# The S5 scan stage of a two-layer diffusion step: the scan chain moved to a PSUM bank of VectorE's own, weights turned in two halves, ScalarE's copies issued ahead of its waits

## The chip, the cores and the metric

One Trainium2 chip, the same program on its 8 cores. Each core computes a window of 192 tokens (six windows of the 1024 sample tokens, two of the 256 prompt tokens), and no core waits for another. The metric is the device time in microseconds (us) of the slowest core, as the median of several runs.

## The reference, cut to what matters

A layer normalises its tokens, projects them, runs two branches side by side (a gated delta rule, eight heads, and S5, a diagonal complex state space model of 64 groups with 64 states each, in both directions), merges them, and ends in a SwiGLU block. The S5 branch of one direction:

```python
lam = lax.complex(a_re, a_im)
a_bar = jnp.exp(lam * dt)
b_bar = ((a_bar - 1.0) / lam)[..., None] * lax.complex(b_re, b_im)
bu = einsum('blgp,gnp->blgn', u, b_bar)
bu = bu.at[:, pos].add(a_bar * h0)
_, hs = lax.associative_scan(_scan_combine, (a_bar, bu), reverse=reverse, axis=1)
y = einsum('blgn,gpn->blgp', real(hs), c_re) - einsum('blgn,gpn->blgp', imag(hs), c_im)
```

## The kernel before, in words

The program has four stages, one after the other with a barrier of the core's engines between them: the input, the heads of the delta rule, `phase_s5`, and `phase_tail` (the output products and the SwiGLU block). The change lies in `phase_s5` alone.

`phase_s5` takes the 64 groups in 16 blocks of four (`NB`, `GB`). For a block it keeps the 8 rows (two directions by four groups) of 128 state partitions side by side (`DG` is 8). Eight neighbouring tokens (`L5`) are one chunk, so that the core's window is 24 chunks (`NCW`), and the 7 slots of context before or behind it 112 chunks. The complex recurrence over chunks is rotated into a real one: each chunk's input is multiplied by a cosine and a sine, the two halves of the partitions (real and imaginary parts) are swapped, a real scan with the decay `r8` runs along the chunks, and the result is rotated back.

Every engine has its own hand-written order, and semaphores tie them. Block b in the loops:

- **TensorE** (lines 1861 to 1962). `chunk_inputs(b + 1)` (L1887) multiplies the turned weights `w1` with the inputs of the next block into `x`, four PSUM banks of which there is one copy; it waits for ScalarE's copy of the weights (`s_w`) and until VectorE has read `x` of block b (`s_gt`). Then `turn_outputs(b - 2)` (L1919), `kernel_rows(b + 1)` (L1872, waits for GpSimd's `cc`), `turn_weights(b + 2)` (L1863: eight 128x128 transposes into `turned`, two PSUM banks), `outputs(b - 1)` (L1903), and matrix-vector products of the modulation (L300) until the next block.
- **VectorE** (lines 2048 to 2152) runs the chain of the block. From `x` it makes the products and sums of the context slots (L2104 to L2107), then `g_in` (`gd`) and `g_tmp` (`gt`), the rotated inputs (L2113, L2115). It finishes the states of block b - 1 (`states`, L2065: `pq` plus `p_swapped`), and prepares the weights of block b + 2 (`input_tables`: L1718 twice, L2057). Then the slot states (L2122, L2125), the swapped half added to `g_in` (L2127), the edge (L2129), `join(b)` (L2078), `take_outputs(b - 2)` (L2072, waits for `turn_outputs`), the first position of `g_in` (L2134), the scan `g_scan` from `g_in` and `scan_decay` (L2138), and two products `pq` (L2141). `gd`, `gs` and `pq` lie in SBUF.
- **ScalarE** (lines 1963 to 2046) swaps halves of partitions for VectorE (L1980 and L1981: `slot_swapped`, `g_swapped`, `edge_swapped`, `p_swapped`), copies the turned weights to SBUF (`weights`, L1969, 1024 columns), fills the decays (L2027), and copies the output rows (`output_rows`, L1988). In block b `own_inputs(b + 1)` and `weights(b + 1)` stand behind the wait for VectorE's slot sums (`s_sums`), and `output_rows(b - 1)` behind the wait for `pq` (`s_pq`).
- **GpSimd** (lines 1810 to 1859) runs up to three blocks ahead: `scaled_weights` (L1824 to L1830, six products on SBUF tensors), `input_weights` of the imaginary part (L1718, two), and `output_weights` (`cc`, L1845, four of 576 columns), which waits until TensorE's `outputs` have freed a slot of its ring of three.
- **SyncE** issues the loads. `toeplitz(b + 1)` waits for VectorE's `join(b + 1)`, stores the kernel rows, waits until they have landed, loads them back in Toeplitz form; behind it in the queue come the loads of the next weights, of the record tables (L1730 to L1732, ring of five) and of the inputs.

Before the loop the gates (16 tiles of a projection, `gates`) run on TensorE, ScalarE and VectorE, and the weights of the first two blocks are turned between them.

Of the kernel before, what the change touches and what calls it, by code (L numbers as in the profile page):

```python
# [20 lines left out]
P = 128  # L21
# [33 lines left out]
GB = 4  # L55
# [1593 lines left out]
def phase_s5(K):  # L1649
    nc = K.nc  # L1650
    with ExitStack() as st:
# [18 lines left out]
        gd, gs = f("g_in", [P, DG, POS5]), f("g_scan", [P, DG, POS5])  # L1670
        decay = f("scan_decay", [P, DG, POS5])
        pq, psw = f("pq", [P, 2, DG, NCW]), f("p_swapped", [P, DG, NCW])
# [7 lines left out]
        turned = bank[:, 5:7, :].rearrange("p b (g c) -> p (b g) c", c=P)  # L1680
# [31 lines left out]
        with nc.Block() as block:  # L1712
# [149 lines left out]
            def _(pe):  # L1862
                def turn_weights(b):  # L1863

                    pe.wait_ge(s_wre, b + 1)
                    if b:
                        pe.wait_ge(s_w, b)
                    for n in range(DG):
                        mm = pe.transpose(turned[:, n, :], flat(wt[0][:, n, :, :]), K.ident[:, :])
                    mm.then_inc(s_turned, 1)  # L1870
# [16 lines left out]
                def chunk_inputs(b):  # L1887
# [3 lines left out]
                    pe.wait_ge(s_w, b + 1)  # L1891
# [40 lines left out]
                turn_weights(0)  # L1932
# [4 lines left out]
                turn_weights(1)  # L1937
# [6 lines left out]
                for b in range(NB):  # L1944
# [6 lines left out]
                    if b + 2 < NB:  # L1951
                        turn_weights(b + 2)
                    if b:
                        outputs(b - 1)
                        if b + 1 < NB:
                            pe.wait_ge(s_ytc, b)
# [7 lines left out]
            def _(act):  # L1964
                def weights(b):
                    act.wait_ge(s_turned, b + 1)
                    if b >= 2:
                        act.wait_ge(s_x, b - 1)
                    act.activation(w1[:, b % 2, :, :], turned, ACT.Copy).then_inc(s_w, 1)  # L1969
# [46 lines left out]
                weights(0)  # L2016
                gates(5, 10)
                act.wait_ge(s_d, 32)
                own_inputs(0)
                gates(10, GATES)  # L2020
                for b in range(NB):
# [5 lines left out]
                    act.activation(split(decay[:, :, 1:]), field("r8", b).to_broadcast([P, 2, GB, NCW]), ACT.Copy).then_inc(s_decay, 1)  # L2027
                    act.wait_ge(s_sums, b + 1)
                    swap(swapped[:, :, :], sums[:, :, :, 1]).then_inc(s_swapped, 1)
                    if b + 1 < NB:  # L2030
                        own_inputs(b + 1)
                        weights(b + 1)
# [7 lines left out]
                    act.wait_ge(s_pq, b + 1)  # L2040
                    swap(psw[:, :, :], pq[:, 1, :, :], 1.0).then_inc(s_psw, 1)
                    if b:
                        output_rows(b - 1)
                output_rows(NB - 1)
# [4 lines left out]
            def _(dve):  # L2049
                def input_tables(b):  # L2050
                    dve.wait_ge(s_bs, b + 1)
                    if b:
                        dve.wait_ge(s_turned, b)
# [481 lines left out]
```

## Time and profile before

| | us |
|---|---|
| runs | 1393.24 median (1393.17 to 1404.37), 3 runs |
| profiled execution | 1402.92 |
| its span (slowest core, core 1) | 1401.4 |
| spans of the eight cores | 1378.7 to 1401.4 |
| mean granted TensorE clock of core 1 | 0.845 |
| busy over the span: TensorE, VectorE, ScalarE, GpSimd | 1063.7, 878.3, 585.0, 423.5 |

Times in the profile are us from the start of the span, on core 1. In a timeline a row is a start, a duration, the engine (PE is TensorE, PEld its weight loads, DVE VectorE, ACT ScalarE, POOL GpSimd, SPq SyncE's queue), the line, what it writes and reads, the count of merged instructions, and in brackets how long the engine sat idle before it and what ended that.

### The profile page before, as it was taken

The numbers are of one execution on the slowest core, as the hardware profiler recorded it, in microseconds if no ns is written. First come the engines' busy times: TensorE is split into PE (matmuls) and PEld (weight loads), VectorE is DVE, ScalarE is ACT, GpSimd is POOL, SyncE is SP. The second block draws the span as 40 slices with busy tenths as digits, with TensorE's granted clock in tenths as the row PEclk, the third lists the DMA queues.
The fourth block names the chain that finished last, engine by engine and source line by source line (L and its number), as shares of the span: only waits on it lengthen the run. The fifth ranks groups of instructions, "written<-read, shape, count | busy, mean of one in ns | idle before, by whom it ended". The sixth has DMA issues, their size and how long they took to land. (4 is left out here: it accounts for less than half of the span.)

```text
span 1401.4 us, 32096 instructions; the slowest of 8 cores (1378.7 to 1401.4 us)
## 1 busy us (share of the span) xinstructions
PE 1063.7 (76%) x11338; PEld 866.4 (62%) x11338; DVE 878.3 (63%) x1996; ACT 585.0 (42%) x1274; POOL 423.5 (30%) x531
## 2 busy tenths in 40 slices
PE   3603988887787788787999867866767667789997
PEld 1202676566556566566656647856656556679996
DVE  5884767566675657465523314669898836657764
ACT  3252354433724364433623313423343327466654
POOL 1593234032141414033142314356666410000000
PEclk9755999789989999789999978757767768889999
DMA  8704130001110020002042236745555436848874
GB/s 255 249 7 159 33 99 17 18 16 53 39 33 17 31 61 17 17 16 70 27 99 52 53 92 175 220 119 142 151 157 143 119 49 215 305 145 251 263 234 150
DMA packets 91117, 152.92 MB, mean 109 GB/s; under 512 B 24400, under 2 KB 60640, under 8 KB 90832
## 3 DMA queue, kind: packets, MB, share of 16 engines
q1 hardware_dynamic: 73408, 144.20, 34.3%
q10 hardware_dynamic: 16896, 5.24, 1.8%
q0 software_dynamic: 656, 1.42, 0.6%
q8 instruction: 94, 1.54, 0.5%
q14 instruction: 63, 0.52, 0.1%
HBM read 136.91 MB, written 13.93 MB: 108 GB/s over the span
## 5 line engine op out<-in xcount | busy, mean ns | idle before, releaser
L284 PE MATMUL bank<-hn,w_pair 128*128 128x396 bf16 (+5 forms) x2112 | 369.8, 326 | 13.2 <-DVE k_ch L1471 6.4
L284 PEld LDWEIGHTS bank<-hn,w_pair 128*128 128x128 bf16 x2112 | 208.4, 103 | 123.5 <-issue 37.6
L260 ACT ACTIVATE w_pair<-w_raw 128x1024 bf16<-128x1024 f32 x156 | 163.2, 1048 | 144.3 <-PE bank L284 27.5
L269 DVE TENSOR_TENSOR w_pair<-w_raw,w_pair 128x1024 bf16<-128x1024 f32 (+1 forms) x113 | 139.9, 1238 | 118.5 <-ACT w_pair L260 117.0
L269 POOL TENSOR_TENSOR w_pair<-w_raw,w_pair 128x1024 bf16<-128x1024 f32 x43 | 91.5, 2129 | 327.1 <-ACT w_pair L260 326.4
L284 PE MATMUL tail_bank<-hn,w_pair 128*128 128x192 bf16 x1056 | 91.4, 250 | 5.0 <-DVE hn L2365 4.0
L284 PEld LDWEIGHTS tail_bank<-hn,w_pair 128*128 128x128 bf16 x1056 | 88.9, 99 | 7.7 <-issue 7.3
L1896 PE MATMUL s_banks<-u_block,w 128*128 128x137 f32 x256 | 60.4, 425 | 41.6 <-ACT w L1969 39.6
L1471 DVE SCALAR_TENSOR_TENSOR k_ch<-bank,conv_w_t,k_ch 128x128 f32<-128x128 f32 (+1 forms) x256 | 76.5, 354 | 18.7 <-ACT k_ch L1302 12.6
L1471 DVE SCALAR_TENSOR_TENSOR v_ch<-bank,conv_w_t,v_ch 128x128 f32<-128x128 f32 (+1 forms) x256 | 76.9, 353 | 13.1 <-ACT v_ch L1302 6.0
L1406 ACT ACTIVATE u<-bank 128x128 f32<-128x128 f32 x88 | 21.9, 279 | 150.1 <-PE bank L1239 149.4
L1896 PEld LDWEIGHTS s_banks<-u_block,w 128*128 128x128 f32 x256 | 56.5, 320 | 42.5 <-issue 42.5
L1845 POOL TENSOR_TENSOR cc<-c_signed,s_records 128x576 f32<-128x576 f32 x64 | 75.7, 1214 | 23.3 <-PE s_banks L1916 23.3
L300 PE MATMUL s_banks<-cond_silu,ada_raw 128*128 128x1 f32 x384 | 54.0, 272 | 25.8 <-ACT y_rows L1988 17.7
L300 PEld LDWEIGHTS s_banks<-cond_silu,ada_raw 128*128 128x128 f32 x384 | 53.1, 223 | 29.6 <-issue 29.6
L284 PE MATMUL s_banks<-hn,w_pair 128*128 128x192 bf16 x384 | 39.2, 271 | 17.0 <-PEq L219 12.7
L1591 DVE SCALAR_TENSOR_TENSOR state_chain<-state_chain,carry,bank 128x128 f32<-128x128 f32 x72 | 22.1, 344 | 43.0 <-PE bank L1257 42.7
L284 PEld LDWEIGHTS s_banks<-hn,w_pair 128*128 128x128 bf16 x384 | 37.4, 108 | 18.4 <-issue 17.5
L1223 PE MATMUL bank<-state_chain,k_ch 128*128 128x128 f32 x112 | 21.0, 315 | 35.6 <-DVEq L1568 35.6
L284 PE MATMUL tail_bank<-acts,w_pair 128*128 128x192 bf16 x528 | 45.1, 246 | 2.9 <-DVE w_pair L269 2.6
L284 PEld LDWEIGHTS tail_bank<-acts,w_pair 128*128 128x128 bf16 x528 | 43.1, 98 | 4.8 <-issue 4.5
L1223 PEld LDWEIGHTS bank<-state_chain,k_ch 128*128 128x128 f32 x112 | 16.7, 211 | 43.5 <-issue 43.2
(390 smaller groups left out, 2179.9 us busy)
## 6 DMA issues: line engine op xcount, KB each, us to landing
w_raw<-in_w_gu SPq DMA_DIRECT2D x44, 512.0 KB, 4.8
w_raw<-in_w_qkvz SPq DMA_DIRECT2D x32, 512.0 KB, 4.5
ada_raw<-in_w_ada SPq DMA_DIRECT2D x24, 512.0 KB, 5.6
ada_raw<-in_w_ada_rows SPq DMA_DIRECT2D x16, 512.0 KB, 5.6
w_raw<-in_w_down SPq DMA_DIRECT2D x16, 512.0 KB, 4.9
u_block<-scratch_u SPq DMA_DIRECT2D x16, 320.0 KB, 5.1
x_t<-in_x SPq DMA_DIRECT2D x8, 560.0 KB, 16.2
scratch_u<-k_ch ACTq DMA_DIRECT2D x16, 272.0 KB, 3.8
```

Source lines behind the costliest of these rows:

```text
L260: act.activation(K.w_pair[:, q % PAIRS, 0, 0:kt, :], K.w_raw[:, q % RAW, 0:kt, :], ACT.Copy).then_inc(K.w_high, 1)
L269: eng.tensor_tensor(K.w_pair[:, q % PAIRS, 1, 0:kt, :], K.w_raw[:, q % RAW, 0:kt, :], K.w_pair[:, q % PAIRS, 0, 0:kt, :], ALU.subtract).th ...
L284: mm = pe.matmul(out, K.w_pair[:, q % PAIRS, w, k, :], x(a, k), start=begin and i == 0, stop=end and i == n - 1)
L300: mm = pe.matmul(out, raw[:, n % raw.shape[1], k, :], K.cond[:, k, 0:1], start=k == 0, stop=k == KT - 1)
L1223: pe.matmul(bank[:, c, 0:C], unit(k_ch[:, par, a], un, k_rev[:, a]), state_of(c, j), start=True, stop=True).then_inc(s.ks, 1)
L1406: act.activation(u[:, c, :], bank[:, c, C:2 * C], ACT.Copy).then_inc(s.u, 1)
L1471: o = dve.scalar_tensor_tensor(out=dst, in0=src, scalar=col, in1=dst, op0=ALU.mult, op1=ALU.add)
L1591: o = dve.scalar_tensor_tensor(out=sv, in0=sv, scalar=K.carry[:, un, PAIR * g + a:PAIR * g + a + 1], in1=bank[:, c, 2 * C:3 * C], op0=ALU. ...
L1845: o = pool.tensor_tensor(dst[:, rows, :, :], csign[:, b % 2, i, rows, :].unsqueeze(2).to_broadcast(sh), powers.unsqueeze(3).to_broadcast(s ...
L1896: mm = pe.matmul(x[:, d, g, :], w1[:, b % 2, n, :], u[:, b % U_RING, g, X_FROM[d]:X_FROM[d] + X5], start=True, stop=True)
```

## The change

- The scan chain's tensors `gd` (now input and output of the scan, in place) and the real half `p_re` of the products move to PSUM bank 6; `gs` and `pq` go, and the imaginary half `p_im` stays in SBUF, where ScalarE swaps it.
- Bank 6 was the second half of `turned`; only VectorE touches it now. The weights are turned in two halves of four rows through bank 5, with a copy of ScalarE's between them (`turn_weights(b, half)`, `weights(b, half)`); `s_w` and `s_turned` count halves.
- TensorE turns the first half of block b + 2 ahead of `outputs(b - 1)` and the second behind it.
- ScalarE issues `own_inputs(b + 1)` and the second half `weights(b + 1, 1)` ahead of its wait for `s_sums`, the first half `weights(b + 2, 0)` behind the edge swap, and `output_rows(b - 1)` ahead of its wait for `s_pq`. Before the loop the halves (0, 0) and (0, 1) are turned and copied back to back, and half (1, 0) is copied after gate 9 of 16.

```diff
-        gd, gs = f("g_in", [P, DG, POS5]), f("g_scan", [P, DG, POS5])
-        pq, psw = f("pq", [P, 2, DG, NCW]), f("p_swapped", [P, DG, NCW])
+        p_im, psw = f("p_im", [P, DG, NCW]), f("p_swapped", [P, DG, NCW])
...
-        turned = bank[:, 5:7, :].rearrange("p b (g c) -> p (b g) c", c=P)
+        turned = bank[:, 5, :].rearrange("p (g c) -> p g c", c=P)
+        gd = bank[:, 6, 0:DG * POS5].rearrange("p (n c) -> p n c", c=POS5)
+        p_re = bank[:, 6, 256:256 + DG * NCW].rearrange("p (n c) -> p n c", c=NCW)
...
-                def turn_weights(b):
+                def turn_weights(b, half):
                     pe.wait_ge(s_wre, b + 1)
-                    if b:
-                        pe.wait_ge(s_w, b)
-                    for n in range(DG):
-                        mm = pe.transpose(turned[:, n, :], flat(wt[0][:, n, :, :]), K.ident[:, :])
+                    if b or half:
+                        pe.wait_ge(s_w, 2 * b + half)
+                    for n in range(GB):
+                        mm = pe.transpose(turned[:, n, :], flat(wt[0][:, half * GB + n, :, :]), K.ident[:, :])
...
-                turn_weights(0)
+                turn_weights(0, 0)
+                turn_weights(0, 1)
...
-                turn_weights(1)
+                turn_weights(1, 0)
+                turn_weights(1, 1)
...
                     if b + 2 < NB:
-                        turn_weights(b + 2)
+                        turn_weights(b + 2, 0)
                     if b:
                         outputs(b - 1)
+                    if b + 2 < NB:
+                        turn_weights(b + 2, 1)
...
-                weights(0)
+                weights(0, 0)
+                weights(0, 1)
                 gates(5, 10)
                 act.wait_ge(s_d, 32)
                 own_inputs(0)
+                weights(1, 0)
                 gates(10, GATES)
...
+                    if b + 1 < NB:
+                        own_inputs(b + 1)
+                        weights(b + 1, 1)
                     act.wait_ge(s_sums, b + 1)
                     swap(swapped[:, :, :], sums[:, :, :, 1]).then_inc(s_swapped, 1)
-                    if b + 1 < NB:
-                        own_inputs(b + 1)
-                        weights(b + 1)
...
-                    act.wait_ge(s_pq, b + 1)
-                    swap(psw[:, :, :], pq[:, 1, :, :], 1.0).then_inc(s_psw, 1)
+                    if b + 2 < NB:
+                        weights(b + 2, 0)
                     if b:
                         output_rows(b - 1)
+                    act.wait_ge(s_pq, b + 1)
+                    swap(psw[:, :, :], p_im[:, :, :], 1.0).then_inc(s_psw, 1)
...
-                        last = dve.tensor_tensor(h[:, rows, :], pq[:, 0, rows, :][:, :, order], psw[:, rows, :][:, :, order], ALU.add)
+                        last = dve.tensor_tensor(h[:, rows, :], p_re[:, rows, :][:, :, order], psw[:, rows, :][:, :, order], ALU.add)
...
-                    dve.tensor_tensor_scan(line(gs), line(decay), line(gd), 0.0, ALU.mult, ALU.add)
+                    dve.tensor_tensor_scan(line(gd), line(decay), line(gd), 0.0, ALU.mult, ALU.add)
...
-                        o = dve.tensor_tensor(split(pq[:, i, :, :]), split(gs[:, :, 0:NCW]), field(("cos", "sin")[i], b)[:, :, :, 0:NCW], ALU.mult)
+                        o = dve.tensor_tensor(split((p_re, p_im)[i][:, :, :]), split(gd[:, :, 0:NCW]), field(("cos", "sin")[i], b)[:, :, :, 0:NCW], ALU.mult)
```

## Rows read from the trace of the kernel before

**Rows 1.** Busy us in a stretch: PE, PEld, DVE, ACT, POOL; PEclk, DMA, GB/s.

```profile
957.00:1101.00 144.00, 102.32 (x1171) 92.84 (x1171) 129.34 (x283) 51.68 (x160) 94.17 (x121) 0.74 0.56 150
```

**Rows 2.** Waits of VectorE, 900 to 1134 us: total us, times, longest.

```profile
DVE y_block L2072 <- PE s_banks L1922: 12.9, 12, 2.8
...
DVE g_in L2134 <- ACT edge_swapped L1981: 1.1, 3, 0.5
...
DVE g_in L2127 <- ACT g_swapped L1981: 0.8, 1, 0.8
```

**Rows 3.** Groups by line, VectorE, 900 to 1134 us: busy us, mean ns, idle before.

```profile
L2141 DVE TENSOR_TENSOR pq<-g_scan,s_records 128x192 f32<-128x192 f32 x32 | 16.1, 541 | 1.9
L2138 DVE TENSOR_TENSOR_SCAN g_scan<-scan_decay,g_in 128x200 f32<-128x200 f32 x16 | 15.1, 944 | 2.3
...
L2065 DVE TENSOR_TENSOR h_block<-pq,p_swapped 128x96 f32<-128x96 f32 x30 | 8.2, 314 | 0.0
...
L2127 DVE TENSOR_TENSOR g_in<-g_in,g_swapped 128x192 f32<-128x192 f32 x16 | 7.2, 448 | 0.8 <-ACT g_swapped L1981 0.8
```

**Rows 4.** Single lines of VectorE: ns least/median/most, first and last start.

```profile
L2138 DVE TENSOR_TENSOR_SCAN g_scan<-scan_decay,g_in x16: 574/1062/1284, 911.5 to 1131.7; 128x200 f32<-128x200 f32 x16
...
L2141 DVE TENSOR_TENSOR pq<-g_scan,s_records x32: 346/358/1318, 912.2 to 1132.8; 128x192 f32<-128x192 f32 x32
...
L2127 DVE TENSOR_TENSOR g_in<-g_in,g_swapped x16: 346/360/571, 909.8 to 1130.1; 128x192 f32<-128x192 f32 x16
...
L2065 DVE TENSOR_TENSOR h_block<-pq,p_swapped x32: 244/253/1212, 920.5 to 1134.4; 128x96 f32<-128x96 f32 x32
...
L2113 DVE TENSOR_TENSOR g_in<-s_banks,s_records x32: 247/248/251, 906.0 to 1128.7; 128x96 f32<-128x96 f32 x32
...
L2104 DVE TENSOR_TENSOR ctx_products<-s_banks,s_records x64: 607/615/626, 901.7 to 1125.6; 128x448 f32<-128x448 f32 x64
...
L2125 DVE TENSOR_TENSOR h_products<-slot_states,s_records x32: 218/294/1201, 909.6 to 1129.8; 128x64 f32<-128x64 f32 x32
```

**Rows 5.** Timeline of two blocks, all engines, 964 to 989 us.

```profile
964.68 0.48 DVE L2078 SCALAR_TENSOR_TENSOR k_rows<-strip_eye,s_skip,k_rows 128x16 f32<-128x16 f32 x1
...
965.37 2.08 POOL L1718 TENSOR_TENSOR wt_im<-b_scaled,s_records 128x512 f32<-128x512 f32 x2 [0.24 <-issue]
...
966.61 1.27 DVE L2138 TENSOR_TENSOR_SCAN g_scan<-scan_decay,g_in 128x200 f32<-128x200 f32 x1
...
972.27 0.58 SPq L1732 DMA_DIRECT2D s_records<-scratch_t  x1
...
973.92 0.25 DVE L2115 TENSOR_TENSOR g_tmp<-s_banks,s_records 128x96 f32<-128x96 f32 x1
...
974.41 1.00 ACT L1969 ACTIVATE w<-s_banks 128x1024 f32<-128x1024 f32 x1
974.42 1.29 DVE L1718 TENSOR_TENSOR wt_re<-b_scaled,s_records 128x512 f32<-128x512 f32 x2
...
975.67 3.47 PE L1896 MATMUL s_banks<-u_block,w 128*128 128x137 f32 x16 [3.57 <-ACT w L1969]
...
977.13 0.40 POOL L1824 TENSOR_TENSOR b_scaled<-bc_block,s_records 128x128 f32<-128x128 f32 x1 [3.63 <-DVE wt_re L2057]
...
982.77 4.54 POOL L1845 TENSOR_TENSOR cc<-c_signed,s_records 128x576 f32<-128x576 f32 x4 [0.28 <-PE s_banks L1916]
...
988.24 1.29 DVE L1718 TENSOR_TENSOR wt_re<-b_scaled,s_records 128x512 f32<-128x512 f32 x2
```

**Rows 6.** Timeline of the second block, 929 to 936 us.

```profile
929.57 5.50 POOL L1845 TENSOR_TENSOR cc<-c_signed,s_records 128x576 f32<-128x576 f32 x4
...
932.98 2.18 DVE L2125 TENSOR_TENSOR h_products<-slot_states,s_records 128x64 f32<-128x64 f32 x2
```

**Rows 7.** Timeline before the loop, 863 to 866 us.

```profile
863.12 1.95 PE L1869 MATMUL s_banks<-ident,wt_re 128*128 128x128 f32 x8
...
865.17 1.03 ACT L1969 ACTIVATE w<-s_banks 128x1024 f32<-128x1024 f32 x1 [5.24 <-PE s_banks L1869]
```

More of the change, by code:

```diff
@@ L1890, in chunk_inputs @@
                     pe.wait_ge(s_first, b + 1)
-                    pe.wait_ge(s_w, b + 1)
+                    pe.wait_ge(s_w, 2 * b + 2)
                     if b:
@@ L1951, in _ @@
                     if b + 2 < NB:
-                        turn_weights(b + 2)
+                        turn_weights(b + 2, 0)
                     if b:
                         outputs(b - 1)
+                    if b + 2 < NB:
+                        turn_weights(b + 2, 1)
+                    if b:
                         if b + 1 < NB:
@@ L1964, in _, with weights @@
             def _(act):
-                def weights(b):
-                    act.wait_ge(s_turned, b + 1)
+                def weights(b, half):
+                    act.wait_ge(s_turned, 2 * b + half + 1)
                     if b >= 2:
                         act.wait_ge(s_x, b - 1)
-                    act.activation(w1[:, b % 2, :, :], turned, ACT.Copy).then_inc(s_w, 1)
+                    act.activation(w1[:, b % 2, half * GB:half * GB + GB, :], turned, ACT.Copy).then_inc(s_w, 1)
                 def rows(b):
@@ L2052, in input_tables @@
                     if b:
-                        dve.wait_ge(s_turned, b)
+                        dve.wait_ge(s_turned, 2 * b)
                     input_weights(dve, b, 0)
```

## The prediction, made before the change was run

> **What bounds the kernel now.** I read the stretches first. The loop over blocks runs from about 901 to 1134 us; its middle stretch of 144 us holds ten blocks, 14.4 us each, and VectorE is busy for 129.3 of them (90%), TensorE for 102, GpSimd for 94, ScalarE for 52 [rows 1]. So a block lasts as long as VectorE's list of work in it, plus the little that VectorE waits. Its waits come next: the only large one is the output copy L2072 behind TensorE's `turn_outputs`, 12.9 us in 12 blocks; the wait for the edge swap shows three times, 0.37 us on average [rows 2]. Then the groups by line beside the least duration of the same line: VectorE's work is in places much longer than it need be. The scan takes 944 ns on average and 574 at the least, the products `pq` 541 and 346 [rows 3, 4]. The timeline says when: the scan of 1.27 us at 966.61 lies on GpSimd's `wt_im` of 965.37 to 967.45 [rows 5]. An instruction of VectorE with one input in PSUM does not show this: L2104 stays between 607 and 626 ns in all 64 cases, L2113 between 247 and 251, though GpSimd is busy in two thirds of the stretch [rows 1, 4]. So two SBUF inputs of VectorE collide with GpSimd's reads, and one does not.
>
> The next stage begins behind a barrier of the core's engines once the loop has ended, so I count a microsecond saved in the loop as one at the end. The profiled execution took 1402.92 us for a span of 1401.4; the median of the runs is 9.7 us lower. The sum is a difference, and I take it off both.
>
> **The change, part by part.** *The chain in PSUM.* Four lines lose their second SBUF input: the scan (decay from SBUF, `gd` from PSUM), `pq`, L2127 and `states` L2065. L2134, which adds two SBUF tensors, keeps both, and only writes to PSUM. Mean less undisturbed duration, times count: scan 16 x (944 - 574) = 5.9 us; `pq` 32 x (541 - 358) = 5.9 (the median, as the longer of the pair is 0.36 undisturbed); L2127 16 x (448 - 360) = 1.4; L2065 30 x (314 - 253) = 1.8 [rows 3, 4]. Sum 15.0 us, all on VectorE's list.
>
> What a PSUM operand costs by itself no row shows for a scan or for a write by VectorE. The nearest are L2113, which reads PSUM (248 ns for 96 columns), and L2065, which reads SBUF (244 for the same 96) [rows 4]: 4 ns dearer. Nine instructions a block touch the new bank, 144 in all, so 0.6 us; I take nothing. The ends: 96 columns leave some 150 ns of L2113 that do not depend on the columns (L2104 has 352 columns more and takes 367 ns more); were that part doubled, the change would lose 144 x 0.15 = 21 us, and were it to vanish, win as much. Both are far from the row, and I keep them as ends with little weight.
>
> The Trainium skill, VectorE: DVE Perf Modes, section on the TRN2 errata, speaks against the change: its table has 58 cycles of fixed cost for SBUF to SBUF and 120 for a PSUM source, so 65 ns more at 0.96 GHz. By it the six instructions of a block that newly read PSUM would give back an estimated 6 us. The two rows just read differ by 4 ns, so the trace doesn't bear it out.
>
> *The weights ahead of the wait.* VectorE has read `x` at 974.17 (the row of 973.92), but TensorE's next `chunk_inputs` starts at 975.67, released by ScalarE's copy of 974.41 to 975.41, which itself stands behind the wait for the sums [rows 5]. With both halves copied before that wait, `chunk_inputs` starts at the reading of `x`, 1.5 us earlier, and `turn_outputs` behind it too. Without the longest, the waits of L2072 sum to 10.1 us in 11 blocks, 0.92 each: shorter than that, so they go. What is late next is the edge swap, at 0.37 us [rows 2], which the output copy hides today. Saved: 11 x (0.92 - 0.37) = 6.1 us. In the block of the longest wait (2.8, and 0.8 for `g_swapped`) VectorE gains the 1.5 us. Sum 7.6.
>
> *Two halves.* Eight transposes stay eight, the copy of 1.00 us becomes two that sum to little more, on an engine that is a third busy: nothing inside the loop. Before the loop it costs. TensorE turned the first weights in 1.95 us and went on to the next gates while ScalarE copied for 1.03 [rows 7]. Now the second half waits for the copy of the first, half of 1.03 if it goes by columns and all of it at most, plus the hand-over of 0.1 us that the two rows show. TensorE idles 0.6 to 1.1 us; I take 0.9. Half (1, 0) and (1, 1) do the same once more, but there the next gate waits for weights still being loaded, so I take 0 of up to 1.1.
>
> *ScalarE's order.* The copy of the output rows now stands ahead of the swap of `p_im`, so this swap waits for TensorE's `outputs(b - 1)`. They end at 982.5, when `cc` is released, 8.3 us behind the reading of `x` at 974.17 [rows 5]; the swap is wanted by `states` of the next block, some 13 us behind it. Its two halves and the row copy are three instructions with fewer columns than the copy of 1.00 us; I take 0.8 each, an estimate on the high side. Hidden, with some 2 us to spare.
>
> *What comes late next.* GpSimd. Its round begins when the record tables land: the loads are issued behind `join`, which ended at 965.16; the last went out at 972.27, GpSimd began at 977.13 and ended `cc` at 987.32, 22.2 us behind that join. VectorE's `wt_re` two blocks on began at 988.24, 0.92 us later [rows 5]. It has two SBUF inputs, and is undisturbed only because `cc` is over by then. Most of GpSimd's round hangs on the join, so if blocks shrink by d, `wt_re` comes 2d closer. These blocks are 13.82 long (974.42 to 988.24); the savings of 22.6 us over 14 blocks leave 14.4 - 1.6 = 12.8, so d is 1.02, and the two would overlap by 1.12 us. A wait of x lengthens the blocks too: x = 1.12 - 2x, so 0.37 us a block, 4.5 over twelve blocks. Bounds: nothing, and one whole instruction of GpSimd for each `wt_re`: where `cc` did run beside such a pair, the two of L2125 took 2.18 us instead of 2 x 0.29, 0.8 more each [rows 4, 6], so 1.6 a block and 19 us.
>
> Sum: 15.0 + 7.6 - 0.9 - 4.5 = 17.2 us. The profiled execution would come to 1385.7, the median to **1376.0**.
>
> **The rivals.** *No collision behind it.* If GpSimd, which VectorE now holds up less, keeps ahead of `wt_re`, the 4.5 stay: 21.7 us, 1371.5. For it: GpSimd is idle for a third of the stretch [rows 1]. Against: what it waits for is the tables, not time.
>
> *The collisions move.* GpSimd reads as much as before, and VectorE's other pairs of SBUF inputs (L1718, L2057, L2122, L2125, L2134) and the copy L2105 stay. If half of the 15.0 us reappears there, 9.7 are left: 1383.5. For it: an instruction that no longer waits brings the next one to GpSimd's sooner. Against: behind the scan and `pq` come L2104, in PSUM, and a reduction with a single input.
>
> *Dearer PSUM reads.* If the six instructions of a block that newly read PSUM pay half of the 150 ns that do not depend on columns once more, 96 x 0.075 = 7.2 us are given back: 1383.2. For it: none of the four lines has yet read PSUM. Against: the pair L2113 and L2065 [rows 4]. The section of the Trainium skill named above would have it so, at 65 ns.
>
> *Slower: the swap of `p_im` too late.* Place: ScalarE, behind the row copy; VectorE then stands at `states` in every block. It decides when `outputs` end later than 12.8 - 3 x 0.8 = 10.4 us behind the reading of `x`, 2.1 us later than today, and what could push them is `kernel_rows` waiting for a `cc` that has slipped as above. Were they 4.5 us later, VectorE would lose 2.4 us in each of 13 blocks, 31 us against 21.7 won: 1402.7. Against: `cc` would have to slip more than its room today. Nor does the change fail to do what it says: after it only VectorE touches bank 6, and none of the four lines has two SBUF inputs.
>
> **How the numbers follow.** Forecast 0.48 (its own range 1370 to 1381), no collision 0.14, collisions move 0.20, dearer PSUM reads 0.09, the far end of PSUM writes (1397) 0.04, late swap 0.05. A measurement of this kernel can tell about 1%, 13.9 us, from no change. Below 1379.3 lie 0.44 of the forecast's 0.48, the 0.14, and 0.04 of the others: faster 0.62. Slower by more than 1% is the worse part of the last two: 0.05. Same: 0.33. The range reaches down to 1366 (no collision, and less left on L2125 and L2134) and up to 1390, past the moved collisions and the dearer reads.
>
> **What would show it.** Right: in the changed profile the scan's most is near its least (574 ns, by up to 0.1), `pq` and L2065 likewise; `chunk_inputs` waits for VectorE's `g_tmp`, not for ScalarE's `w`; L2072 no longer waits in the middle blocks and L2134 waits 0.3 to 0.4 us for the edge swap; `wt_re` shows some durations above 0.69 us while `cc` runs; a block is 12.8 to 13.2 us. Wrong: a scan whose least is above 0.7 us (PSUM dearer), the sum of L1718, L2057, L2122, L2125, L2134 and L2105 up by 7 us (collisions moved), VectorE waiting for `p_swapped` at L2065 (swap late), or GpSimd waiting for nothing any more.

## The result, and the profile after

The changed kernel takes 1382.58 us (median of 8 runs), the kernel before 1394.95 in the same series: ratio 0.9913, 95% interval [0.9884, 0.9941], so 12.1 us won, with 8 to 16 in the interval. This ratio, like all below, is of the fast runs alone (one of the 8 took 1445.73 us, with one half of its cores at a lower granted clock), and is not the quotient of the two medians. The forecast was 17.2 us and 1376.0. The profiled execution took 1382.25 us against the forecast 1385.7, but part of that is not the change: another execution of the kernel before took 1392.0 us where the profiled one took 1402.9 (first experiment). The page's head, and the same middle stretch of the loop as in [rows 1], with the same columns:

```profile
span 1380.7 us, 32174 instructions; the slowest of 8 cores (1363.4 to 1380.7 us)
```

```profile
957.00:1101.00 144.00, 114.34 (x1275) 100.56 (x1275) 134.83 (x311) 58.13 (x186) 103.19 (x127) 0.76 0.60 163
```

More instructions pass in the same 144 us (311 of VectorE's where there were 283), and VectorE is fuller than before, 134.8 us of 144 against 129.3. So blocks are shorter, but VectorE's time in one, by the block lengths below some 12.9 us before and 12.3 now, did not fall as the removed work says. Its groups by line, 880 to 1140 us (busy us, mean ns, idle before), answer to [rows 3]; tiles in the new bank show as `s_banks`:

```profile
L1719 DVE TENSOR_TENSOR wt_re<-b_scaled,s_records 128x512 f32<-128x512 f32 x28 | 26.8, 996 | 4.0 <-POOLq L1832 4.0
L2067 DVE TENSOR_TENSOR wt_re<-wt_re,wt_im 128x1024 f32<-128x1024 f32 x14 | 21.2, 1514 | 2.0 <-POOL wt_im L1719 1.1
...
L2075 DVE TENSOR_TENSOR h_block<-s_banks,p_swapped 128x96 f32<-128x96 f32 x32 | 6.6, 249 | 2.1 <-ACT p_swapped L1987 2.1
```

The four lines of the chain (L2148, L2151, L2137, L2075) have lost what they had above their least. Least, median and most of single lines, as in [rows 4]:

```profile
L2148 DVE TENSOR_TENSOR_SCAN s_banks<-scan_decay,s_banks x16: 578/579/579, 915.1 to 1113.1; 128x200 f32<-128x200 f32 x16
...
L2151 DVE TENSOR_TENSOR s_banks<-s_banks,s_records x16: 366/366/367, 915.8 to 1113.8; 128x192 f32<-128x192 f32 x16
...
L2137 DVE TENSOR_TENSOR s_banks<-s_banks,g_swapped x16: 352/359/367, 913.5 to 1111.5; 128x192 f32<-128x192 f32 x16
...
L2075 DVE TENSOR_TENSOR h_block<-s_banks,p_swapped x32: 248/248/257, 921.5 to 1116.8; 128x96 f32<-128x96 f32 x32
...
L2123 DVE TENSOR_TENSOR s_banks<-s_banks,s_records x32: 255/256/258, 909.6 to 1110.1; 128x96 f32<-128x96 f32 x32
...
L1719 DVE TENSOR_TENSOR wt_re<-b_scaled,s_records x28: 677/754/1658, 910.4 to 1088.9; 128x512 f32<-128x512 f32 x28
...
L2115 DVE COPY slot_states<-h x16: 165/400/1069, 907.4 to 1107.5; 128x8 f32<-128x8 f32 x16
```

The scan is 578 to 579 ns in all 16 blocks, where it went from 574 to 1284 [rows 4]. The weights have gone the other way: `wt_re` has a mean of 996 ns and a least of 677 (before, an undisturbed pair takes 1.29 us at 974.42 [rows 5]). The waits of the loop, 880 to 1140 us (total us, times, longest), beside [rows 2]:

```profile
PE s_banks L1897 <- DVE g_tmp L2125: 31.1, 14, 4.0
...
DVE y_block L2082 <- PE s_banks L1923: 6.8, 4, 4.0
...
DVE s_banks L2144 <- ACT edge_swapped L1987: 3.6, 11, 0.5
...
DVE h_block L2075 <- ACT p_swapped L1987: 2.1, 1, 2.1
```

`chunk_inputs` (L1897) now waits for VectorE's reading of `x`, no longer for ScalarE's copy; the output copy L2082 waits in 4 blocks and not in 12; the edge swap is late next, 0.33 us each. All this the prediction names. What it has too small is here, one block in single rows of the timeline:

```profile
955.13 1.16 POOL L1846 TENSOR_TENSOR cc<-c_signed,s_records 128x576 f32<-128x576 f32 x1
955.61 1.23 DVE L1719 TENSOR_TENSOR wt_re<-b_scaled,s_records 128x512 f32<-128x512 f32 x1
956.25 1.62 POOL L1846 TENSOR_TENSOR cc<-c_signed,s_records 128x576 f32<-128x576 f32 x1
956.76 1.65 DVE L1719 TENSOR_TENSOR wt_re<-b_scaled,s_records 128x512 f32<-128x512 f32 x1
957.83 1.60 POOL L1846 TENSOR_TENSOR cc<-c_signed,s_records 128x576 f32<-128x576 f32 x1
958.48 2.03 DVE L2067 TENSOR_TENSOR wt_re<-wt_re,wt_im 128x1024 f32<-128x1024 f32 x1
```

Read the ends, start plus duration, in turn: 956.29, 956.84, 957.87, 958.41, 959.43, 960.51. They alternate between the engines, and the time from one end to the next (0.55 for a `wt_re`, 1.03 for a `cc`) is a little less than one instruction takes undisturbed; so I read the rest of its duration as waiting for the other engine. Both pay: a `wt_re` of 0.68 us takes 1.65, and the four products of `cc`, 4.54 us at 982.77 [rows 5], take 6.41 here, as the same timeline merges them:

```profile
955.13 6.41 POOL L1846 TENSOR_TENSOR cc<-c_signed,s_records 128x576 f32<-128x576 f32 x4
```

The Trainium skill, SBUF — State Buffer, section "Who interferes with whom", says that a VectorE instruction with two SBUF inputs contends with one of GpSimd that reads SBUF, and that one with at most one SBUF input does not, outside the 2-port perf modes. The same page, section "SBUF: two separate sides", says that whichever starts first has the shared pair of ports for the whole instruction. The flat 579 ns of the scan and these rows agree. The copy L2115, with one SBUF input, does not stay flat (165 to 1069 ns); the prediction counted it with the lines that collide, though it says that one input does not.

**Where the time went, by stage.** The program's stages, from the trace of all eight cores (mean us; the loop from its first context products to the last `join`, cut in two at the slot sums of block 2, so that what is called the first three blocks ends there and the later blocks begin there):

```
                     heads  ahead of loop  blocks 0-2  later blocks  to the tail   tail
before               832.8           64.1        36.9         187.9         14.6  253.3
before, once more    832.1           62.9        35.5         188.6         14.4  250.7
changed              831.8           66.3        35.1         171.9         14.5  252.2
```

The loop gives 17.4 us (224.5, the mean of two, to 207.0). The stage ahead of it takes back 2.8. Between the two executions of one kernel the heads differ by 0.7 us and the tail by 2.6, so nothing is read from them.

**Where it went inside a block.** From the slot sums of block 2 to those of block 13, eleven blocks, mean of eight cores, us per block; before is the mean of its two executions:

```
                                         before  changed
length of a block                         14.38    13.10
chain: scan, p_re and p_im, L2137, L2075   3.48     2.15   -1.33
waits of output copy and edge swap         0.80     0.26   -0.54
wt_re, its sum L2067, copy L2115           3.18     4.27   +1.09
sums and products of slots, edge sum       1.51     1.02   -0.49
```

Summed over the whole loop the four differences are -15.9, -7.0, +12.6 and -5.4 us.

### The profile page after: what moved, and what is told of

Read it like the earlier page. It is cut to its first block and busy times, and to the rows that moved or that the text cites. A ratio compares the mean times of both kernels' runs of the same rounds, so it can differ in the third digit from the quotient of the medians.

```text
span 1380.7 us, 32174 instructions; the slowest of 8 cores (1363.4 to 1380.7 us)
## 1 busy us (share of the span) xinstructions
PE 1063.2 (77%) x11338; PEld 860.0 (62%) x11338; DVE 867.3 (63%) x1996; ACT 586.1 (42%) x1290; POOL 424.7 (31%) x531
## 5 line engine op out<-in xcount | busy, mean ns | idle before, releaser
L284 PE MATMUL bank<-hn,w_pair 128*128 128x396 bf16 (+5 forms) x2112 | 371.7, 327 | 13.3 <-DVE k_ch L1471 6.5
L1846 POOL TENSOR_TENSOR cc<-c_signed,s_records 128x576 f32<-128x576 f32 x64 | 83.5, 1336 | 8.6 <-PE s_banks L1917 8.6
L1471 DVE SCALAR_TENSOR_TENSOR v_ch<-bank,conv_w_t,v_ch 128x128 f32<-128x128 f32 (+1 forms) x256 | 76.9, 353 | 13.1 <-ACT v_ch L1302 5.9
L1897 PE MATMUL s_banks<-u_block,w 128*128 128x137 f32 x256 | 59.1, 418 | 33.0 <-DVE g_tmp L2125 31.1
L1897 PEld LDWEIGHTS s_banks<-u_block,w 128*128 128x128 f32 x256 | 55.0, 312 | 34.0 <-issue 34.0
L284 PE MATMUL s_banks<-hn,w_pair 128*128 128x192 bf16 x384 | 39.8, 274 | 17.3 <-PEq L219 12.3
L300 PEld LDWEIGHTS s_banks<-cond_silu,ada_raw 128*128 128x128 f32 x384 | 46.4, 199 | 9.5 <-issue 9.5
L300 PE MATMUL s_banks<-cond_silu,ada_raw 128*128 128x1 f32 x384 | 47.2, 254 | 6.4 <-DMA ada_raw<-in_w_ada 4.4
```

Source lines behind the costliest of these rows:

```text
L284: mm = pe.matmul(out, K.w_pair[:, q % PAIRS, w, k, :], x(a, k), start=begin and i == 0, stop=end and i == n - 1)
L300: mm = pe.matmul(out, raw[:, n % raw.shape[1], k, :], K.cond[:, k, 0:1], start=k == 0, stop=k == KT - 1)
L1471: o = dve.scalar_tensor_tensor(out=dst, in0=src, scalar=col, in1=dst, op0=ALU.mult, op1=ALU.add)
L1846: o = pool.tensor_tensor(dst[:, rows, :, :], csign[:, b % 2, i, rows, :].unsqueeze(2).to_broadcast(sh), powers.unsqueeze(3).to_broadcast(s ...
L1897: mm = pe.matmul(x[:, d, g, :], w1[:, b % 2, n, :], u[:, b % U_RING, g, X_FROM[d]:X_FROM[d] + X5], start=True, stop=True)
```

## The experiments

Each kernel is timed beside the kernel before, and the ratio to it is given with its 95% interval. Edits are to the changed kernel, but for the first.

**The kernel before, once more.** No edit.

> The kernel before once more, unchanged, for a second profile. The changed kernel's loop over blocks is 17.8 us shorter than before in the two profiles at hand (mean over the eight cores, from the first slot products to the last join), but the timed difference is 12.4 us. Theory: the profiled execution of before was 9.7 us above the median of its runs, and part of the difference of the profiles is that. Then the loop here is shorter than 224.8 us in the mean, or the stages ahead of it and behind it are. Rival: the loop is 224 to 226 us here too and the stages around it are as they were; then some 2 us of the gain are lost ahead of the loop (66.3 against 64.1 us) and the rest is the scatter of the slowest core. Ratio to before 1.000 within 0.3%.

Ratio 1.0001 [0.997, 1.0032]. Its loop takes 224.1 us, against 224.8 in the profiled execution of before, and its mean core 5.4 us less (1384.2 against 1389.6), nearly all outside the loop. So the loop's gain is not scatter, and some 5 us of the difference between the two profiles are.

**The chain back in SBUF**, the rest as changed; measured twice, the trace taken from the second.

```diff
-        gd = bank[:, 6, 0:DG * POS5].rearrange("p (n c) -> p n c", c=POS5)
-        p_re = bank[:, 6, 256:256 + DG * NCW].rearrange("p (n c) -> p n c", c=NCW)
+        gd = f("g_in", [P, DG, POS5])
+        p_re = f("p_re", [P, DG, NCW])
```

> The changed kernel with the scan chain back in SBUF (in place, as in the change): the halves and ScalarE's order alone. My theory (the chain's part is 15 us of work on VectorE that collides with GpSimd, the order's part 7.6 us of waits): the scan is again 900 ns or more on average, the output copy no longer waits in the middle blocks, and the kernel is 3 to 7 us faster than before, so 6 to 9 us slower than the changed one. Rival (the order does all of it): as fast as the changed kernel, 12 us below before. Rival (the halves cost more than the order gives): not faster than before.

> The halves and ScalarE's order with the scan chain in SBUF once more, unchanged, to see where the collisions lie without them being told from a disturbed profile. Theory (the chain's collisions are back, but the order has moved GpSimd's work against VectorE's too): a block takes 13.4 to 13.9 us, the scan, its products and the states together are 0.8 to 1.3 us a block longer than in the changed kernel, VectorE's weight products are shorter than there, and the ratio to before is 0.993 to 0.997. Rival (the timed 0.9951 was scatter, and the order alone gives nothing or all): above 0.998, or 0.991.

Ratios 0.9951 [0.9924, 0.9978] and 0.9966 [0.9934, 0.9999]. Groups by line of the second, 880 to 1140 us:

```profile
L1719 DVE TENSOR_TENSOR wt_re<-b_scaled,s_records 128x512 f32<-128x512 f32 x28 | 21.7, 816 | 3.7 <-POOLq L1832 3.7
...
L2075 DVE TENSOR_TENSOR h_block<-p_re,p_swapped 128x96 f32<-128x96 f32 x32 | 15.6, 529 | 2.1 <-ACT p_swapped L1987 2.1
...
L2148 DVE TENSOR_TENSOR_SCAN g_in<-scan_decay,g_in 128x200 f32<-128x200 f32 x16 | 10.8, 673 | 2.3
```

With the order and the halves alone the later blocks take 180.4 us, 7.8 less than before; the chain in PSUM is worth 8.5 more. The collisions now sit on L2075 (529 ns, undisturbed 249), and `wt_re` has fewer (816). GpSimd's round meets whatever stands beside it.

**ScalarE's copies behind its waits**, with the chain in PSUM and the turn in halves kept.

```diff
+                    act.wait_ge(s_sums, b + 1)
+                    swap(swapped[:, :, :], sums[:, :, :, 1]).then_inc(s_swapped, 1)
                     if b + 1 < NB:
                         own_inputs(b + 1)
                         weights(b + 1, 1)
-                    act.wait_ge(s_sums, b + 1)
-                    swap(swapped[:, :, :], sums[:, :, :, 1]).then_inc(s_swapped, 1)
...
-                    if b:
-                        output_rows(b - 1)
                     act.wait_ge(s_pq, b + 1)
                     swap(psw[:, :, :], p_im[:, :, :], 1.0).then_inc(s_psw, 1)
+                    if b:
+                        output_rows(b - 1)
```

> The changed kernel with ScalarE's second half of the weights back behind the wait for the slot sums, and the copy of the output rows back behind the swap of the products: the chain in PSUM alone. My theory: the scan stays at 0.58 us, the chunk inputs start about 1.2 us later behind VectorE's reading of the block before, the output copy waits again, some 0.5 to 1 us in most blocks, and the kernel is 3 to 7 us slower than the changed one, 5 to 9 us faster than before. Rival (the order is worth nothing, since VectorE is held by GpSimd at the weights of the next block all the same): as fast as the changed kernel.

Ratio 0.9918 [0.9889, 0.9948]; later blocks 174.5 us. TensorE waits for the copy again:

```profile
PE s_banks L1897 <- ACT w L1975: 30.7, 13, 3.4
```

yet VectorE loses only 2.6 us in these blocks: it waits 0.34 us a block at the output copy (0.04 when ahead), less at the edge swap. So the chain alone is worth 13.7 us there (188.2 to 174.5), the order alone 7.8, and both 16.3 and not 21.5.

**The tables early.** Are the collisions GpSimd's lateness? The loads of its tables go ahead of SyncE's wait for the kernel rows' store.

```diff
                     sync.dma_start(K.scratch_k[b].rearrange("g p k c -> (g p) k c"), ks[:, :, :]).then_inc(s_kd, 16)
+                    for n in range(3 if b == 0 else b + 4, min(b + 5, NB)):
+                        load_weights(n)
+                        if n > 3:
+                            load_table(n)
...
-                    if b == 0:
-                        load_weights(3)
-                    if b + 4 < NB:
-                        load_weights(b + 4)
-                        load_table(b + 4)
```

> The changed kernel with the loads of the weights and record tables of four blocks ahead issued right behind the store of the kernel rows, ahead of the wait for its landing, instead of behind the Toeplitz loads. Theory (in the changed kernel GpSimd's round starts when the tables land, so its last products lie on VectorE's weights of the next block, which take 2.34 us or more in 9 of 13 blocks instead of 1.37): GpSimd begins its round some 4 us earlier after a join, the weights of VectorE fall back towards 1.4 us, and the kernel is 6 to 10 us faster than the changed one. Rival (GpSimd always lies on something; the collision moves on to other instructions): within 3 us of the changed kernel, with the excess now on other lines. Rival (its round is held by the outputs of TensorE): the products start no earlier behind a block's reading, and nothing changes.

Ratio 0.9913 [0.9889, 0.9936]. The wait for the tables shrinks (rows of GpSimd's waits on core 2, the changed kernel and this one, 880 to 1140 us):

```profile
POOL b_scaled L1825 <- DMA s_records<-scratch_t: 32.2, 9, 5.6
```

```profile
POOL b_scaled L1824 <- DMA s_records<-scratch_t: 5.4, 7, 1.2
```

and the collisions move on: `wt_re` falls from 2.15 to 1.72 us a block, the products of slots rise from 0.47 to 1.20 and the edge sum from 0.26 to 0.59. In one group:

```profile
L2134 DVE TENSOR_TENSOR h_products<-slot_states,s_records 128x64 f32<-128x64 f32 x32 | 16.2, 544 | 1.2
```

544 ns where the changed kernel has 297. A block is 13.59 us, the later blocks 177.5; only the first three blocks gain (30.9 us). The expected 6 to 10 us did not come; the rival, that the collision moves on, did.

**Two banks for the first turns.** The second halves of blocks 0 and 1 go through bank 6, which is still free.

```diff
-        turned = bank[:, 5, :].rearrange("p (g c) -> p g c", c=P)
+        turned = lambda b, half: bank[:, 6 if b < 2 and half else 5, :].rearrange("p (g c) -> p g c", c=P)
...
-                    if b or half:
-                        pe.wait_ge(s_w, 2 * b + half)
+                    if b:
+                        pe.wait_ge(s_w, 2 if b == 1 else 2 * b + half)
...
+                    if b == 0:
+                        dve.wait_ge(s_w, 4)
```

> The changed kernel with the weights of the first two blocks turned without a wait between their halves: the second half goes through bank 6, which the scan chain does not use before the loop. Theory (the halves before the loop cost what the stage ahead of the loop gained: 66.0 us in the three profiles with halves, 63.5 in the two of before, and TensorE idles 0.84 and 0.85 us behind ScalarE's half copies): TensorE goes straight on, the stage takes 63 to 64.5 us in the mean of the cores, and the kernel is 1 to 3 us faster than the changed one, ratio to before 0.989 to 0.991. Rival (the stage's 2.5 us are its scatter from run to run, between 58.9 and 67.6 us on single cores of before): the stage stays at 65 to 66 us and the time at that of the changed kernel.

Timeline of the changed kernel before the loop, as in [rows 7], and below it of this one:

```profile
864.87 1.09 PE L1870 MATMUL s_banks<-ident,wt_re 128*128 128x128 f32 x4
...
866.06 0.60 ACT L1975 ACTIVATE w<-s_banks 128x512 f32<-128x512 f32 x1 [1.86 <-PE s_banks L1870]
...
866.80 1.09 PE L1870 MATMUL s_banks<-ident,wt_re 128*128 128x128 f32 x4 [0.84 <-ACT w L1975]
...
883.44 0.63 PE L1870 MATMUL s_banks<-ident,wt_re 128*128 128x128 f32 x4 [0.85 <-ACT w L1975]
```

```profile
861.79 1.95 PE L1870 MATMUL s_banks<-ident,wt_re 128*128 128x128 f32 x8
...
863.53 1.33 PE L284 MATMUL s_banks<-hn,w_pair 128*128 128x192 bf16 x7
```

The two stalls of 0.84 and 0.85 us are gone. Ratio 0.991 [0.9881, 0.9939]: too small to show in the time. In the stage it shows: over eight kernels here with one bank (the changed one among them) it has a mean of 66.2 us, 65.7 to 66.9; with two banks (this one and two below) 65.0, 64.5 and 63.5; before 64.1 and 62.9.

**The fourth block's loads early.** Its tables and weights' inputs are loaded before the loop, ahead of `load_inputs(2)`.

```diff
                 load_table(3)
+                load_weights(3)
+                load_table(4)
                 load_inputs(2)
...
-                    if b == 0:
-                        load_weights(3)
                     if b + 4 < NB:
                         load_weights(b + 4)
-                        load_table(b + 4)
+                        if b:
+                            load_table(b + 4)
```

> The changed kernel with the loads of the fourth block's weights and the fifth block's tables ahead of the modulation weights instead of behind the first Toeplitz loads. GpSimd idles 27 to 32 us for these weights, and the second block takes 21 us from sums to sums. Issuing all later loads early as well (the run before) made the first three blocks 4.2 us shorter and the later ones 5.6 us longer. Theory (the early part alone keeps the first gain and leaves the later blocks as in the changed kernel): the first three blocks take 25 to 31 us instead of 35.1, the rest 172 us, and the kernel is 4 to 9 us faster than the changed one. Rival (the second block is then held by something else, the tables or the inputs): 0 to 3 us.

Ratio 0.9846 [0.9813, 0.9878]. The first three blocks take 29.9 us and not 35.1, the later ones 172.5. In the changed kernel VectorE waits 4.0 us for the `wt_re` at 925.89 (the idle time of L1719 above); here that group has none:

```profile
L1719 DVE TENSOR_TENSOR wt_re<-b_scaled,s_records 128x512 f32<-128x512 f32 x28 | 27.3, 1016 | 0.0
```

**`cc` in eight instructions** of 288 columns, not four of 576.

```diff
-                            sh = [P, GB, L5 + 1, P_S5]
-                            o = pool.tensor_tensor(dst[:, rows, :, :], ...)
+                            sh = [P, GB // 2, L5 + 1, P_S5]
+                            for n in range(0, GB, 2):
+                                two = slice(d * GB + n, d * GB + n + 2)
+                                o = pool.tensor_tensor(dst[:, two, :, :], ...)
```

> The changed kernel with GpSimd's output weights written by eight instructions of 288 columns instead of four of 576. Theory (an instruction of VectorE with two SBUF inputs waits for the one GpSimd instruction that is under way, so the wait is bounded by its length): the excess of VectorE's weight products while these run falls to about half (L1719 from 2.15 us a block towards 1.75, L2067 from 1.46 towards 1.34), a block is 0.3 to 0.6 us shorter, and the kernel is 3 to 7 us faster than the changed one. Rival (VectorE and GpSimd share the reads in proportion, whatever their instructions' length): the excess stays at 1.0 us a block and the time at that of the changed kernel, or 1 to 2 us above it as GpSimd issues more.

Ratio 0.9882 [0.9827, 0.9937]; later blocks 175.6 us, `wt_re` 2.17 us a block as before. A single collision is shorter (1.13 to 1.18 us for each of the two), but there are more of them:

```profile
957.33 1.18 DVE L1719 TENSOR_TENSOR wt_re<-b_scaled,s_records 128x512 f32<-128x512 f32 x1
957.91 1.13 POOL L1848 TENSOR_TENSOR cc<-c_signed,s_records 128x288 f32<-128x288 f32 x1
958.43 1.16 DVE L1719 TENSOR_TENSOR wt_re<-b_scaled,s_records 128x512 f32<-128x512 f32 x1
```

The forecast that the sum falls missed. The ratio is lower than the changed kernel's, but the two intervals overlap and the loop is no shorter (208.5 us against 207.1).

**A quarter of `cc`.** From the fourth block on three of the four products are left out.

```diff
+                            if b >= CC_RING and (i, d) != (1, 1):
+                                continue
```

> The changed kernel in which GpSimd writes only the last quarter of the output weights from the fourth block on (three of the four products of L1845 before are left out, the other three quarters keep what earlier blocks left). It prices the collision that the change brought. Theory (VectorE's weight products are longer by 0.98 us a block in the changed kernel than before because these products of GpSimd lie on them): L1719 falls back to 1.37 to 1.45 us a block and L2067 to 1.23, a block takes 11.7 to 12.3 us instead of 13.1, and the kernel is 9 to 15 us faster than the changed one. Rival (VectorE's weight products collide with any GpSimd work, and the scaled weights take the place): L1719 stays above 1.8 us and the gain is under 5 us.

Ratio 0.9903 [0.9872, 0.9935]; a block 13.00 us, `wt_re` 2.16. GpSimd's busy time in a block falls from 9.9 to 5.9 us, and GpSimd waits for tables instead:

```profile
POOL b_scaled L1825 <- DMA s_records<-scratch_t: 77.1, 11, 9.6
```

`wt_re` is as long without most of `cc`, so it is not `cc` as such, and a GpSimd with less to do doesn't run ahead: its round hangs on the loads behind `join`. The other lines do gain: the copy L2115 falls from 0.66 to 0.28 us a block, the slots' lines and the edge sum from 1.02 to 0.84. VectorE's waits take most of it back, 0.2 us more at the output copy and the edge swap and 0.2 for the weights.

**Both together:** the tables early and a quarter of `cc` (three of its four products left out).

> The changed kernel with two edits together: the weights and tables of block b + 4 are issued right behind the store of the kernel rows, as in the run with the tables early, and from the fourth block on only the last quarter of `cc` is written, as in the run with a quarter of `cc`; left out are three of the four products of that tile. Theory: a block of about 13 us is held by two things together, GpSimd's `cc` against VectorE's two-input instructions, and behind it the round from the join through the table loads to GpSimd's scaling and on to VectorE's weights; either edit alone leaves the other. With both gone, GpSimd no longer waits for tables (under 15 us in the loop, where the quarter of `cc` alone left 77.1), `wt_re` takes 1.3 to 1.6 us a block, a block takes 11.3 to 12.3 us, and the later blocks of the loop 150 to 163 us instead of 171.9; time 12 to 22 us below the changed kernel. Rival: the block is bound elsewhere, by VectorE's own chain with TensorE and ScalarE; then the block stays at 12.8 to 13.3 us, the later blocks at 170 us or more, and the time changes by less than 6 us, of which 4 come from the first blocks.

Ratio 0.9837 [0.9745, 0.9929]; later blocks 169.9 us, a block 12.94, so the theory's 11.3 to 12.3 missed and the rival's 12.8 to 13.3 held. The rival's reason, that the block is bound elsewhere, is not shown by that: `wt_re`, its sum and the copy fall by 1.22 us a block, and other lines grow by as much. GpSimd still waits some 42 us for tables. The timeline of a block:

```profile
989.87 0.40 POOL L1824 TENSOR_TENSOR b_scaled<-bc_block,s_records 128x128 f32<-128x128 f32 x1 [3.39 <-DMA s_records<-scratch_t]
...
990.18 1.49 DVE L1719 TENSOR_TENSOR wt_re<-b_scaled,s_records 128x512 f32<-128x512 f32 x2
...
991.89 1.38 POOL L1827 TENSOR_TENSOR b_tmp<-bc_block,s_records 128x128 f32<-128x128 f32 x1
...
993.42 0.95 DVE L2136 TENSOR_TENSOR h_products<-slot_states,s_records 128x64 f32<-128x64 f32 x2
...
994.53 2.08 POOL L1719 TENSOR_TENSOR wt_im<-b_scaled,s_records 128x512 f32<-128x512 f32 x2 [0.24 <-issue]
...
994.92 0.70 DVE L2089 SCALAR_TENSOR_TENSOR k_rows<-strip_eye,s_skip,k_rows 128x16 f32<-128x16 f32 x1
...
995.72 0.93 DVE L2145 TENSOR_TENSOR s_banks<-edge,edge_swapped 128x8 f32<-128x8 f32 x1
```

With `cc` nearly gone, the scaling (0.40 us alone, 1.38 here) and `wt_im` meet the products of slots (0.95 where 0.44 is free), `join` (0.70 for 0.23) and the edge sum (0.93 for 0.17). VectorE has gaps of 0.66 us in a block.

**Better versions.** The three edits for the first blocks and `cc` together, and the two for the first blocks alone (two banks, loads early):

> The three edits of this call together. Theory (each acts at its own place: ahead of the loop, in the first three blocks, in the others): the sum of the three, 8 to 16 us faster than the changed kernel, ratio to before 0.980 to 0.986. Rival (the early start of the first blocks meets the shorter instructions with the same gain): no more than the best of the three.

> The changed kernel with the first halves turned through two banks and with the fourth block's loads early, without the shorter instructions of GpSimd. Theory (the two act at different places, 1.3 us ahead of the loop and 5.2 us in the first three blocks): stage ahead of the loop 64 to 65 us, first three blocks 29 to 31 us, ratio to before 0.981 to 0.986. Rival (the shorter instructions were what helped in the run with all three): 0.987 or above.

Ratios 0.9842 [0.9805, 0.9878] and 0.9828 [0.9774, 0.9881] (1374.88 and 1374.58 us). The second needs no shorter `cc` and is as good: ahead of the loop 63.5 us, first blocks 31.1, later ones 172.0. It beats both kernels.

## Why the prediction came out as it did

- **The chain in PSUM** (15.0 us): 15.9 over the loop. Right in mechanism, by the flat durations of the four lines. The size of the sum is in part luck, as its parts miss both ways: the scan 6.4 (forecast 5.9), the products 4.6 (5.9), L2137 1.7 (1.4), the states 3.3 (1.8).
- **The price of a PSUM operand** (taken as nothing): the scan 5 ns more than its least before, L2123 8 more, the product to PSUM 18 more than its twin to SBUF (366 against 348). In all (5 + 2 x 8 + 18 ns) some 0.04 us a block, 0.6 over the loop, which is what the prediction's pair of rows (4 ns) came to. The far ends and the rival with dearer reads fall. The 65 ns worked out from the Trainium skill, VectorE: DVE Perf Modes, section on the TRN2 errata, are not in these rows.
- **The waits** (7.6 us): 7.0 over the loop. Right, with the edge swap late next. But the terms do not add: in the later blocks the chain alone gave 13.7, the order alone 7.8, both 16.3.
- **What comes late next** (4.5 us) is the step that failed, in its size. Its place was right (`wt_re` against `cc`), and so was its cause, GpSimd's round tied to the landing of the tables. Its sum took the shortening d from one block of 13.82 us to a mean of 12.8; from mean to mean d is 14.4 - 12.8 = 1.6, by which the same working gives 0.76 us a block and 9.1 in all. In the traces `wt_re` begins 0.92 us behind the end of `cc` before (the median of blocks 2 to 13 on all cores) and 1.8 us ahead of it now, where the forecast had 0.37. And it counted `cc`'s remaining length once, as though VectorE waited it out and went on. The rows show turns: each of three instructions of VectorE waits for one of GpSimd, which is itself made longer by the last, so the overlap grows while it lasts. These lines and the copy L2115 rose by 12.6 us over the loop. The upper bound of one whole instruction for each `wt_re` (19 us) was the better picture. Against it stand 5.4 us that the forecast didn't count, on lines that met GpSimd before and now do so less. Net 7.2.
- **The rival "collisions move"**: its mark was the two-input lines and the copy up by 7 us; they rose by 12.6 - 5.4 = 7.2. So its mark came: about half of the chain's gain was lost again elsewhere. But the rival puts this on top of the forecast's 4.5, which leaves 9.7 us, and here it stands in their place: 15.0 + 7.6 - 0.9 - 7.2 is 14.5.
- **The sum for the loop**: forecast 18.1, measured 17.4. The lines above make 15.7 of it (15.9 + 7.0 + 5.4 - 12.6); the rest lies in smaller waits of VectorE that the forecast didn't price, 1.0 us of them at `x` (L2114). That the two sums are so near is in part luck.
- **Ahead of the loop** (0.9): the first stall is 0.84 us as forecast, but the second, taken as nothing because the next gate would wait anyway, costs 0.85 as well. With two banks the stage is 1.8 us shorter (66.2 to a mean of 64.3), so both stalls count. The whole cost is 2.7 us (66.2 against 63.5); the 0.9 that the banks don't explain stay open.
- **The base**: a difference within the traces is 17.4 - 2.7 = 14.7 us; the runs give 12.1, with 8 to 16 in the interval. The 2.6 between are less than the scatter of heads and tail, and stay open.
- **The time**: 1382.58 us lies outside the forecast's own 1370 to 1381 and next to the 1383.5 of the moved collisions. A gain above 1%, to which the prediction gave 0.62, did not come: it is 0.9%.
- **The slow rival** falls: in the loop VectorE waits for `p_swapped` once (2.1 us), behind the last block.

**What holds a block at 13 us.** Take each of VectorE's lines above its least duration. In the eleven middle blocks that excess is 2.6 to 2.7 us a block before and 1.9 in the changed kernel: 0.8 at `wt_re`, 0.5 at the copy L2115, 0.2 at L2067, the rest on the slots, the edge sum and `join`. It is VectorE's list made longer by GpSimd's round wherever it falls. Moving the round earlier left 2.5 us of it, cutting `cc` finer 2.1, and tables early with a quarter of `cc` 1.9; a quarter of `cc` alone left 1.3, but VectorE's waits grew by 0.4. All these blocks take 12.94 to 13.59 us. With all of GpSimd's reads out of its way a middle block would take an estimated 13.1 - 1.9 = 11.2 us; it was not tried. The end of the loop doesn't show it: 11.1 us lie between the slot sums of the last two blocks, but there VectorE prepares no weights (some 2.5 us) and waits 2.4 us for the output copy (mean of eight cores; the row is core 2's):

```profile
1103.65 0.26 DVE L2082 COPY y_block<-s_banks 128x96 f32<-128x96 f32 x1 [2.18 <-PE s_banks L1923]
```

## What to carry to other kernels

When an instruction is freed from contention for a shared resource, ask which one of the same engine meets the other side's work next, and price the meeting as turns in which both engines are made longer. Count gains that stem from the same slack once: two edits worth 13.7 and 7.8 us alone gave 16.3. And look at the start of a loop apart from its middle: here two loads issued earlier were worth 5.2 us in the first three blocks, where none of the edits to GpSimd's work won more than 2.0 in all the others.

## What was not expected of the hardware

VectorE can run a scan from and into the same PSUM bank at 579 ns for 200 columns, 5 ns above its least from SBUF. Halving the length of GpSimd's instructions does not halve what VectorE loses to them: `cc` in eight is 667 ns each at the least against 1157 in four, so 15% longer in all, and the collisions with `wt_re` sum to the same. And GpSimd loses where it meets them: over the eleven middle blocks of all cores the mean of a `cc` product rose from 1170 to 1301 ns. Its other products gained as much, as they no longer meet the chain, so that GpSimd is busy for 9.9 us a block against 10.0 before.
